# Expert blocks of 96 rows in four column groups, with rows scattered to their places in device memory

## The chip, the cores and the metric

One core of one Trainium2 chip runs the whole program. The metric is the device time of one execution in microseconds (us).

## The reference

One decoder layer in fp32 for 512 prompt rows and 8 x 4 sample rows that attend to a paged cache of 4096 rows each. Attention (two head groups, latent and forgetting) is followed by a mixture of experts: 4 groups of 8 experts, the best group and in it the best two experts for each row, so 544 rows make 1088 visits to 32 experts of width 256. Every row's result is the weighted sum of its two experts' outputs:

```
h2   = modulated rmsnorm(x1)                  # 544 x 1024
for each row: group = argmax, two experts in it, weights w0, w1
y_e  = (silu(h2 @ w_gate[e]) * (h2 @ w_up[e])) @ w_down[e]   # 1024 -> 256 -> 1024
out  = x1 + gate * rmsnorm(w0 * y_e0 + w1 * y_e1)
```

For the reference's inputs the fullest expert is visited by 67 rows, the mean one by 34.

## The kernel before, in words

Five engines run programs of their own and meet at semaphores: PE (matmuls and transposes, into the banks of ps), ACT and DVE (copies out of ps, activations, arithmetic), POOL (indirect DMAs: gathers and scatters) and SP (plain DMAs). All tiles in SBUF have the name "region" in the trace.

The program has these stages:
- Projections of all rows, and attention of the prompt, to 357 us.
- The attention of the sample rows: a loop of eight iterations, one per sample, to 1065 us. POOL gathers pages of latents, rotary keys, keys and values (lines 480 and following: one indirect DMA for 128 rows each) as PE frees the buffers. SP loads the four new rows of the sample at the start of its iteration, vnew and cnew (lines 382 and 383).
- The middle stage, to 1267 us. SP (lines 386 to 415) loads a table, zeroes the eight overflow blocks of y_rows from SBUF (line 388), waits for that, zeroes block_rows (line 391), and loads w_o (line 392), the rows x and the routers. PE multiplies by w_o, the rows are normalized (h2), ACT and DVE copy them out of ps in halves (lines 724 and 1706), two buffers in turn, and SP stores them to h2_rows in device memory (line 415). Router, top two, and on DVE the place of every visit (lines 1770 to 1806): block number and row in the block.
- POOL then builds the lists of rows: ten scatters of row numbers into block_rows (line 523), one for each of five tiles of rows and two visits, then a load of the table back (line 527) and a cast (line 529).
- The expert loop, 32 steps to 1645 us (PE: lines 1252 to 1300). A block holds CAP = 128 rows. POOL gathers an expert's 128 rows from h2_rows into one of two buffers hg (line 480), two steps ahead. Places of a block that no row fills are gathered too. SP loads the three weights of an expert, 1 MB each, into one of four buffers (line 407), when the step four before has done its down product.
- The last stage gathers each row's two outputs from y_rows, adds them, normalizes and stores.

One step of the expert loop on PE is: gate and up (8 matmuls of 128x512, one for each 128 of the 1024), eight transposes of the next expert's rows, the down product of the expert before (4 matmuls of 128x512), two transposes of the activation. fp32 matmuls run as two passes. ACT computes silu from ps (line 736) and copies the outputs out (line 744), and issues their store, 512 KB, to y_rows (line 746). DVE copies the transposed rows (line 1810), multiplies the gate with the up half (line 1819) and copies the transposed activation (line 1813). The column groups of PE are not used apart in this loop; in the attention loop they are: matmuls with 32 columns of weights go to one of four groups.

An expert with more than 128 rows takes further blocks at the end of y_rows behind a branch.

Of the kernel before, what the change touches and what calls it, by code (L numbers as in the profile page):

```python
# [14 lines left out]
I32 = mybir.dt.int32  # L15
# [23 lines left out]
CAP = P  # L39
KB = -(-TOK // CAP)  # L40
NCOL = EXP * KB
OVER = 2 * TOK // CAP
# [61 lines left out]
def moe_constants():  # L104

    p = np.arange(P)
    tab = {}
    tab["token"] = np.arange(NT)[None, :] * P + p[:, None]
    tab["first_row"] = np.tile(CAP * np.arange(EXP), (P, 1))
    tab["first_block"] = np.tile(KB * np.arange(EXP), (P, 1))  # L110
    k, e = 1 + p // EXP, p % EXP
    tab["over_block"] = (KB * e + k)[:, None]
    tab["over_expert"] = e[:, None]
    tab["zeros"] = np.zeros((P, NCOL))
    return side_by_side(tab)
# [26 lines left out]
def layer(nc, a, o, cst, where, h2_rows, block_rows, y_rows, cst2, where2):  # L142
# [3 lines left out]
    with ExitStack() as ctx:  # L146
# [146 lines left out]
        act_s, act_u = sb(F, plus(EW, 4096)), sb(F, plus(EW, 4352))  # L293
        actT = split(sb(2 * P, plus(EW, 4608)), b=P)
        hgT = split(sb(KD * P, HT0), b=P)
        ysb = [sb(D, plus(HT0, D)), sb(D, plus(HT0, 2 * D))]
        pair = [[sb(D, plus(ZF0, D * (2 * q + j))) for j in range(2)] for q in range(2)]
# [5 lines left out]
        tabf = qflat[:, 960:960 + NCOL]  # L303
        tabi = qflat[:, 960 + NCOL:960 + 2 * NCOL].bitcast(U32)
# [3 lines left out]
        placef = split(krT4[:, 0:4 * NT], b=NT)  # L308
        placei = split(krT4[:, 20:20 + 4 * NT], b=NT).bitcast(U32)
        wsel = split(krT4[:, 40:40 + 2 * NT], b=NT)  # L310
        over = krT4[:, 64:64 + P]
        overT, rank, osel = krT4[:, 304:304 + P], krT4[:, 193:194], krT4[:, 280:280 + 2 * OVER]
        ybase = [krT4[:, 432 + EXP * q:432 + EXP * (q + 1)] for q in range(2)]
        olistf = krT4[:, 204:204 + 2 * OVER + 1]
        olisti = krT4[:, 224:224 + 2 * OVER + 1].bitcast(I32)
        ocolf = krT4[:, 250:251]
        ocoli = krT4[:, 251:252].bitcast(U32)
# [3 lines left out]
        y_blocks = y_rows.rearrange("(c p) n -> c p n", p=CAP)  # L321
# [10 lines left out]
        def _(sp):  # L332
# [58 lines left out]
            sp.dma_start(block_rows, C2["zeros"]).then_inc(sem("table_zero"), 16)  # L391
# [33 lines left out]
            flag = sp.value_load(olisti[0:1, 2 * OVER:2 * OVER + 1], min_val=0, max_val=OVER)  # L425
            with sp.If(flag > 0):
                sp.wait_ge(sem("down"), EXP)
                for m in range(OVER):
                    if m:
                        sp.wait_ge(sem("down"), EXP + m)  # L430
                    c = sp.value_load(olisti[0:1, m:m + 1], min_val=0, max_val=NCOL - 1)
                    e = sp.value_load(olisti[0:1, OVER + m:OVER + m + 1], min_val=0, max_val=EXP - 1)
                    load_expert(e, 0, sem("ew_in0"))
                    sp.dma_start(ocolf, block_rows[:, bass.ds(c, 1)], allow_slow_non_contiguous=True).then_inc(sem("ocol_in"), 16)
                    sp.wait_ge(sem("y_taken"), EXP + 2 * m + 2)
                    sp.dma_start(y_blocks[EXP + m], ysb[0]).then_inc(sem("y_out0"), 16)
                    sp.wait_ge(sem("y_out0"), 8 * EXP + 16 * (m + 1))
# [9 lines left out]
        def _(pool):  # L447
# [67 lines left out]
            pool.wait_ge(sem("const2_in"), 16)  # L515
            pool.tensor_copy(placei[:, :, :], placef[:, :, :]).then_inc(sem("placei"), 1)
            pool.tensor_copy(olisti, olistf).then_inc(sem("olist"), 1)
            pool.wait_ge(sem("placei"), 1)
            pool.wait_ge(sem("table_zero"), 16)
            flat_table = block_rows.rearrange("p (n o) -> (p n) o", o=1)  # L520
# [6 lines left out]
            pool.dma_start(tabf, block_rows).then_inc(sem("table_in"), 16)  # L527
            pool.wait_ge(sem("table_in"), 16)
            pool.tensor_copy(tabi, tabf).then_inc(sem("placei"), 1)
            pool.wait_ge(sem("placei"), 2)  # L530
            pool.wait_ge(sem("h2_out0"), 48)
            pool.wait_ge(sem("h2_out1"), 32)
            for n in range(EXP):
                if n >= 2:
                    pool.wait_ge(sem("h_ps"), n - 1)
# [1370 lines left out]
```

## Time and profile before

| what | value |
|---|---|
| device time, three runs | 1722.91 us median (1701.06 to 1725.45) |
| device time of the profiled execution | 1699.54 us |
| span of its core | 1697.7 us |
| granted clock of TensorE, mean | 0.921 |
| busy: PE, DVE, ACT, POOL | 1417.5, 523.5, 309.8, 205.7 us |

The span runs from the first instruction to the last in the trace; the device time has 1.8 us more around it. Starts are counted from the span's beginning. PE is the engine that multiplies, PEld its weight loads. The granted clock is the share of full speed that the chip allowed TensorE. A row of the timeline gives start, duration, engine, line, operation, output and input, and in brackets the idle time before it with what ended it. A row with x16 stands for 16 records merged; of fp32 matmuls each pass has its own record in the chain and the timeline. DMA share is the mean busy share of the core's 16 DMA engines.

### The profile page before, as it was taken

The numbers are of one execution on the slowest core, as the hardware profiler recorded it, in microseconds if no ns is written. First come the engines' busy times: TensorE is split into PE (matmuls) and PEld (weight loads), VectorE is DVE, ScalarE is ACT, GpSimd is POOL, SyncE is SP. The second block draws the span as 40 slices with busy tenths as digits, with TensorE's granted clock in tenths as the row PEclk, the third lists the DMA queues.
The fourth block names the chain that finished last, engine by engine and source line by source line (L and its number), as shares of the span: only waits on it lengthen the run. The fifth ranks groups of instructions, "written<-read, shape, count | busy, mean of one in ns | idle before, by whom it ended". The sixth has DMA issues, their size and how long they took to land.

```text
span 1697.7 us, 25550 instructions
## 1 busy us (share of the span) xinstructions
PE 1417.5 (83%) x10745; PEld 797.3 (47%) x10745; DVE 523.5 (31%) x1252; ACT 309.8 (18%) x658; POOL 205.7 (12%) x231
## 2 busy tenths in 40 slices
PE   4989996579898989898989898596519999999980
PEld 1234443246666666566666565343504444444430
DVE  0031003534444444444343444113331111111115
ACT  2010001023232323232323222013100111111111
POOL 1000000031212121212121210000030000000002
PEclk8989997889999999999999999798559999999995
DMA  9862001074747474847566672820505999999933
GB/s 292 302 233 70 11 0 62 0 308 145 275 173 266 165 277 152 293 166 280 184 252 212 214 250 101 304 103 0 201 27 166 372 371 366 366 372 369 364 128 128
DMA packets 138374, 353.15 MB, mean 208 GB/s; under 512 B 13286, under 2 KB 80950, under 8 KB 120723
## 3 DMA queue, kind: packets, MB, share of 16 engines
q0 software_dynamic: 27472, 177.58, 29.2%
q1 hardware_dynamic: 106188, 157.25, 27.0%
q10 hardware_dynamic: 4608, 16.78, 2.4%
q8 instruction: 82, 1.34, 0.3%
q14 instruction: 24, 0.20, 0.0%
HBM read 323.47 MB, written 28.11 MB: 207 GB/s over the span
## 4 chain that ended last, share of the span: by engine, by line
PE 69%; issue 14%; DVE 8%; DMA 4%; ACT 3%; POOL 1%; SPq 1%; DVEq 0%; ACTq 0%; POOLq 0%
PE ps L779 54%; PE ps L782 15%; DMA region<-in_cache_fox_k_dram,region 1%; DMA region<-in_w_ada_dram 1%; DVE region L1569 1%; DVE ps L1565 1%; DMA region<-y_rows,region 1%; ACT region L657 1%; DVE region L1664 1%; DVE region L1612 1%; ACT region L649 1%; POOL block_rows L523 1%; DVE region L1470 0%; DVE region L1570 0%; DVE region L1862 0%
## 5 line engine op out<-in xcount | busy, mean ns | idle before, releaser
L779 PE MATMUL ps<-region 128*32 128x128 f32 (+11 forms) x8444 | 1121.6, 342 | 106.7 <-ACT region L657 18.4
L779 PEld LDWEIGHTS ps<-region 128*32 128x32 f32 (+5 forms) x8444 | 538.8, 132 | 599.0 <-issue 483.9
L782 PE MATMUL ps<-region 128*128 128x128 f32 (+3 forms) x2301 | 371.2, 291 | 125.6 <-DMA region<-h_rows,region 25.7
L782 PEld LDWEIGHTS ps<-region 128*128 128x128 f32 (+3 forms) x2301 | 266.7, 149 | 252.0 <-issue 172.9
L1536 DVE COPY region<-ps 128x512 f32<-128x512 f32 x128 | 88.5, 692 | 149.3 <-PE ps L782 149.3
L625 ACT ACTIVATE region<-ps 128x512 f32<-128x512 f32 x128 | 76.6, 598 | 307.8 <-PE ps L782 307.8
L480 POOL DMA_INDIRECT region<-in_cache_fox_v_dram,region x64 | 59.9, 936 | 337.0 <-PE ps L779 238.3
L480 POOL DMA_INDIRECT region<-in_cache_fox_k_dram,region x64 | 60.2, 941 | 203.7 <-PE ps L782 127.2
L1819 DVE TENSOR_TENSOR region<-region,ps 128x256 f32<-128x256 f32 x32 | 13.5, 421 | 223.9 <-ACT region L736 223.9
L649 ACT ACTIVATE region<-ps,region 128x128 f32<-128x128 f32 (+3 forms) x64 | 33.8, 528 | 183.4 <-DVE region L1570 99.1
L480 POOL DMA_INDIRECT region<-h_rows,region x32 | 29.9, 934 | 307.7 <-PE ps L782 307.0
L736 ACT ACTIVATE region<-ps 128x256 f32<-128x256 f32 x32 | 12.3, 385 | 256.4 <-PE ps L779 256.4
L744 ACT ACTIVATE region<-ps 128x1024 f32<-128x1024 f32 x32 | 32.8, 1024 | 126.4 <-PE ps L779 126.4
L1810 DVE COPY region<-ps 128x1024 f32<-128x1024 f32 x32 | 39.2, 1225 | 25.2 <-PE ps L782 24.1
L1392 DVE COPY region<-ps 128x512 f32<-128x512 f32 (+2 forms) x10 | 6.7, 671 | 129.4 <-PE ps L779 129.4
L1344 DVE TENSOR_TENSOR region<-ps,region 9x512 f32<-9x512 f32 x12 | 8.1, 679 | 93.7 <-PE ps L779 93.7
L1813 DVE COPY region<-ps 128x256 f32<-128x256 f32 x32 | 13.6, 425 | 75.7 <-PE ps L782 75.7
L1583 DVE RECIPROCAL region<-region 128x1 f32<-128x1 f32 x64 | 10.5, 164 | 85.0 <-PE ps L779 85.0
L1565 DVE TENSOR_TENSOR ps<-ps,region 128x128 f32<-128x128 f32 x64 | 19.2, 300 | 54.5 <-PE ps L779 52.4
L480 POOL DMA_INDIRECT region<-in_cache_fox_logf_dram,region x8 | 7.7, 965 | 227.7 <-DVEq L1496 225.6
L1545 DVE COPY region<-ps 128x512 f32<-128x512 f32 x32 | 22.0, 686 | 25.3 <-PE ps L782 24.1
L630 ACT ACTIVATE region<-ps 128x512 f32<-128x512 f32 x32 | 19.1, 596 | 57.7 <-PE ps L782 57.7
(226 smaller groups left out, 522.8 us busy)
## 6 DMA issues: line engine op xcount, KB each, us to landing
region<-in_w_gate_dram SPq DMA_DIRECT2D x32, 1024.0 KB, 8.6
region<-in_w_up_dram SPq DMA_DIRECT2D x32, 1024.0 KB, 11.3
region<-in_w_down_dram SPq DMA_DIRECT2D x32, 1024.0 KB, 14.3
region<-in_w_ada_dram SPq DMA_DIRECT2D x12, 2048.0 KB, 8.0
y_rows<-region ACTq DMA_DIRECT2D x32, 512.0 KB, 7.5
region<-in_w_in_dram SPq DMA_DIRECT2D x3, 2048.0 KB, 8.1
region<-in_x_prompt_dram SPq DMA_DIRECT2D x2, 2048.0 KB, 17.2
y_rows<-region SPq DMA_DIRECT2D x8, 512.0 KB
```

Of the source, the lines that this page charges most:

```text
L480: pool.indirect_dma_start(out=dst, out_offset=None, in_=rows_, in_offset=bass.IndirectOffsetOnAxis(ap=index, axis=0)).then_inc(done, 16)
L523: pool.indirect_dma_start(out=flat_table, in_=C2["token"][0:rows[t], t:t + 1], in_offset=None, out_offset=bass.IndirectOffsetOnAxis(ap=pla ...
L625: act.activation(kTs[:, (c % 2) * CJ + j % CJ, :], tb, ACT.Copy).then_inc(*took(("k", j)))
L630: act.activation(latTs[c % 2], tb, ACT.Copy).then_inc(*took(("lat", c)))
L649: act.activation(Pp[i % 2][:, 0:n], bank(i % 2, n), ACT.Exp, bias=nm[:, i:i + 1], scale=MLA_SCALE if i % 2 == KIND_M else 1.0, accum_out=p ...
L744: act.activation(ysb[q % 2], ps[:, 2048:3072], ACT.Copy).then_inc(sem("y_taken"), 1)
L779: return pe.matmul(out, l, r, start=start, stop=stop, skip_group_check=True)
L782: return pe.transpose(out, in_, ident[0:in_.shape[0], 0:in_.shape[0]])
L1536: cp(kTs[:, (c % 2) * CJ + j % CJ, :], tb).then_inc(*took(("k", j)))
L1545: cp(latTs[c % 2], tb).then_inc(*took(("lat", c)))
L1565: nxt(tt(sc[:, qb * P:n], sc[:, qb * P:n], C["causal"], ALU.add))
L1810: return cp(hgT.rearrange("p k n -> p (k n)"), ps[:, 0:D])
```

## The change

Blocks shrink from CAP = 128 rows to 96, and the matmuls of an expert are cut to column groups of 32 rows:
- Gate and up: for each 128 of the contraction, groups 0 to 2 hold the three 32-row parts and take 384 of the 512 columns each. Group 3 takes the last 128 columns of the three parts, one after another; its results stand in partitions 96 to 127, beside each other. ACT copies the whole 128x384 out (gu_s), three transposes bring it back to the right partitions, ACT takes silu of the gate from ps and DVE multiplies.
- Down: for each 128 of the contraction, both halves of 384 columns in groups 0 to 2, then the last 256 columns of the three parts in group 3. ACT copies 96x768 out, DVE three pieces of 32x256 (y_edge).
- Rows move to places. hs_rows and y_rows have 4480 rows each (32 x 96, and 11 overflow blocks of 128). POOL scatters the normalized rows themselves, ten indirect DMAs, to hs_rows; h2 has five buffers, h2_rows and its stores are gone, block_rows with its reload too. In the loop POOL loads an expert's rows (rows_load) and scatters its outputs to y_rows with a list (sloti) in which places without a row lie out of bounds, and those move nothing.
- hs_rows and y_rows are filled with zeros from a 128x1024 array in device memory: SP issues two DMAs in each of the sample iterations 0 to 6, 640 rows each. The eight zero stores of y_rows in the middle stage, and the waits there, are gone.

```diff
+CAP = 96
+SIDE = CAP // 32
+GW, DW = 2 * F * SIDE // 4, D * SIDE // 4
+OB = 128
+YROWS = EXP * CAP + OVER * OB
+ZPARTS = 7
...
                 sp.dma_start(cnew[0:NS, :], o["s_ckv"][bass.ds(b, 1), 0].rearrange("b s n -> (b s) n")).then_inc(sem("new_in"), 16)
+                if b < ZPARTS:
+                    for rows_d in (hs_rows, y_rows):
+                        part = rows_d[YROWS // ZPARTS * b:YROWS // ZPARTS * (b + 1), :].rearrange("(c p) n -> c p n", p=P)
+                        sp.dma_start(part, zero_rows.unsqueeze(0).broadcast_to(part.shape)).then_inc(sem("hs_zero"), 16)
             sp.wait_ge(sem("loop_done"), 3)
             sp.dma_start(moe_tab, cst2).then_inc(sem("const2_in"), 16)
-            for m in range(OVER):
-                sp.dma_start(y_blocks[EXP + m], ctab[:, 0:D]).then_inc(sem("c_in"), 16)
-            sp.wait_ge(sem("c_in"), 32 + 16 * OVER)
-            sp.wait_ge(sem("const2_in"), 16)
-            sp.dma_start(block_rows, C2["zeros"]).then_inc(sem("table_zero"), 16)
             sp.dma_start(wo[:, :, :], a["w_o"][0].rearrange("(k p) n -> p k n", p=P)).then_inc(sem("wo_in"), 16)
...
-            for t in range(NT):
-                sp.wait_ge(sem("h2_a"), t + 1)
-                sp.wait_ge(sem("h2_d"), t + 1)
-                sp.dma_start(h2_rows[t * P:t * P + rows[t], :], xn2[t % 2][0:rows[t], :]).then_inc(sem(f"h2_out{t % 2}"), 16)
...
+            pool.wait_ge(sem("hs_zero"), 32 * ZPARTS)
+            pool.wait_ge(sem("h2_a"), NT)
+            pool.wait_ge(sem("h2_d"), NT)
             for t in range(NT):
                 for j in range(2):
-                    pool.indirect_dma_start(out=flat_table, in_=C2["token"][0:rows[t], t:t + 1], in_offset=None,
+                    pool.indirect_dma_start(out=hs_rows, in_=h2r[t][0:rows[t], :], in_offset=None,
                                             out_offset=bass.IndirectOffsetOnAxis(ap=placei[0:rows[t], j, t:t + 1], axis=0)
                                             ).then_inc(sem("scattered"), 16)
             pool.wait_ge(sem("scattered"), 32 * NT)
-            pool.dma_start(tabf, block_rows).then_inc(sem("table_in"), 16)
...
+            def rows_load(n):
+                pool.indirect_dma_start(out=hg[n % 2][0:CAP, :], out_offset=None, in_=hs_rows, in_offset=slot_rows(n),
+                                        bounds_check=EXP * CAP - 1, oob_is_err=False).then_inc(sem(f"hg_in{n % 2}"), 16)
+            for n in range(2):
+                rows_load(n)
             for n in range(EXP):
-                if n >= 2:
-                    pool.wait_ge(sem("h_ps"), n - 1)
-                gather(hg[n % 2], h2_rows, tabi[:, KB * n:KB * n + 1], sem(f"hg_in{n % 2}"))
+                if n + 2 < EXP:
+                    pool.wait_ge(sem("h_ps"), n + 1)
+                    rows_load(n + 2)
+                pool.wait_ge(sem("y_taken"), n + 1)
+                pool.wait_ge(sem("y_edge"), n + 1)
+                pool.indirect_dma_start(out=y_rows, in_=ysb[n % 2][0:CAP, :], in_offset=None, out_offset=slot_rows(n),
+                                        bounds_check=EXP * CAP - 1, oob_is_err=False).then_inc(sem(f"y_out{n % 2}"), 16)
...
             def gate_up(q):
                 for k in range(KD):
-                    l = mm(bank(2), hgT[:, k, :], wgu[q][:, k, :], k == 0, k == KD - 1)
+                    for g in range(SIDE):
+                        mm(bank(2)[HQ * g:HQ * g + HQ, 0:GW], hgT[:, k, HQ * g:HQ * g + HQ], wgu[q][:, k, 0:GW], k == 0, k == KD - 1)
+                    for g in range(SIDE):
+                        l = mm(bank(2)[CAP:P, g * P:(g + 1) * P], hgT[:, k, HQ * g:HQ * g + HQ], wgu[q][:, k, GW:2 * F], k == 0 and g == 0, k == KD - 1)
                 return l
...
+            def down(q):
                 for k in range(2):
+                    for half in range(2):
+                        for g in range(SIDE):
+                            mm(bank(4 + half)[HQ * g:HQ * g + HQ, 0:DW // 2], actT[:, k, HQ * g:HQ * g + HQ],
+                               wdn[q][:, k, half * (DW // 2):(half + 1) * (DW // 2)], k == 0, k == 1)
+                    for g in range(SIDE):
+                        l = mm(bank(4 + g // 2)[CAP:P, g % 2 * F:g % 2 * F + F], actT[:, k, HQ * g:HQ * g + HQ],
+                               wdn[q][:, k, DW:D], k == 0 and g % 2 == 0, k == 1)
+                return l
```

How SP's queue stands at the end of the sample loop and the start of the middle stage, before (out_dram holds the sample's new rows, moe_constants a table):

```order
L382 DMA region<-out_dram 4x512
L383 DMA region<-out_dram 4x128
L386 DMA region<-moe_constants_dram 128x231
L388 DMA y_rows<-region 128x1024 x8
L391 DMA block_rows<-region 128x160
L392 DMA region<-in_w_o_dram 128x8x1024
L395 DMA region<-in_x_prompt_dram 128x4x1024
```

The same place after, with the last iteration that has zero stores and the one without:

```order
L383 DMA region<-out_dram 4x512
L384 DMA region<-out_dram 4x128
L388 DMA hs_rows<-zeros_dram 5x8x16384
L388 DMA y_rows<-zeros_dram 5x8x16384
L383 DMA region<-out_dram 4x512
L384 DMA region<-out_dram 4x128
L391 DMA region<-moe_constants_dram 128x77
L392 DMA region<-in_w_o_dram 128x8x1024
L395 DMA region<-in_x_prompt_dram 128x4x1024
```

Two DMAs, cut 5x8x16384, stand behind the small loads of each of seven iterations, and w_o has moved up to the table.

POOL's program from the routing to the expert loop, before:

```order
L516 CAST region<-region 128x20
L517 CAST region<-region 128x17
L523 DMA block_rows<-region 20480x1 x10
L527 DMA region<-block_rows 128x160
L529 CAST region<-region 128x160
L480 DMA region<-h_rows,region 128x1024 x32
```

And after (L530 is rows_load, L541 the scatter of the outputs):

```order
L512 CAST region<-region 128x10
L513 CAST region<-region 128x32
L514 CAST region<-region 128x12
L521 DMA hs_rows<-region 4480x1024 x10
L530 DMA region<-hs_rows,region 96x1024 x3
L541 DMA y_rows<-region 4480x1024
L530 DMA region<-hs_rows,region 96x1024
L541 DMA y_rows<-region 4480x1024
```

The loads of rows, which stood in a row of 32, now alternate with the scatters of outputs, a load for two experts further on behind the scatter of each expert.

PE's program over one step of the expert loop, before (L779 is the matmul helper, L782 the transpose helper):

```order
L779 MATMUL ps<-region 128x512 x8
L782 MATMUL ps<-region 128x128 x8
L779 MATMUL ps<-region 128x512 x4
L782 MATMUL ps<-region 128x128 x2
L779 MATMUL ps<-region 128x512 x8
```

And after (the helpers are L794 and L797), from the last part of gate and up to the first of the next step:

```order
L794 MATMUL ps<-region 32x384 x3
L794 MATMUL ps<-region 32x128 x3
L797 MATMUL ps<-region 128x128 x8
L794 MATMUL ps<-region 32x384 x6
L794 MATMUL ps<-region 32x256 x3
L794 MATMUL ps<-region 32x384 x6
L794 MATMUL ps<-region 32x256 x3
L797 MATMUL ps<-region 128x128 x3
L794 MATMUL ps<-region 32x384 x3
L794 MATMUL ps<-region 32x128 x3
```

The eight matmuls of gate and up have become 48 on 32-row parts, the four of the down product 18; in the latter the three pieces of the fourth group stand behind the six of both halves.

## Rows read from the trace of the kernel before

**Rows 1.** Windows by stage: columns in the first line, after each stretch its length.

```profile
core 0: us, PE busy (x) PEld busy (x) DVE busy (x) ACT busy (x) POOL busy (x), PEclk, DMA share, GB/s
883.90:972.60 88.70, 80.67 (x1060) 54.94 (x1059) 37.94 (x100) 24.84 (x57) 17.80 (x19) 0.98 0.63 222
883.90:922.00 38.10, 35.31 (x420) 23.71 (x423) 17.30 (x43) 11.42 (x21) 9.36 (x10) 0.96 0.80 288
922.00:942.00 20.00, 18.20 (x254) 12.40 (x247) 8.98 (x19) 6.40 (x17) 0.00 (x0) 1.00 0.14 52
1065.00:1267.00 202.00, 119.21 (x423) 70.29 (x421) 56.48 (x164) 28.22 (x56) 12.76 (x16) 0.73 0.37 128
1267.00:1645.00 378.00, 369.68 (x1088) 179.72 (x1088) 66.18 (x96) 45.07 (x64) 28.91 (x31) 0.98 0.90 321
```

**Rows 2.** The chain that ended last, expert loop: start, length, what.

```profile
1331.92 6.87 PE ps L779 x16
1339.66 3.44 PE ps L779 x8
1343.32 6.87 PE ps L779 x16
```

**Rows 3.** Timeline of PE and its weight loads in the attention loop.

```profile
1000.18 0.43 PE L779 MATMUL ps<-region 128*32 128x128 f32 x8
1000.54 0.66 PE L782 MATMUL ps<-region 128*128 128x128 f32 x4
1001.13 0.43 PE L779 MATMUL ps<-region 128*32 128x128 f32 x8
...
1010.11 0.81 PEld L779 LDWEIGHTS ps<-region 128*32 128x32 f32 x32 [0.17 <-issue]
```

**Rows 4.** DMA queues, 530.5 to 532 us: packets, MB, share of 16 engines.

```profile
q1 hardware_dynamic: 16, 0.01, 2.1%
```

**Rows 5.** Timeline of SP's DMA issues, 528 to 545 us: start, issue time.

```profile
528.79 0.25 SPq L382 DMA_DIRECT2D region<-out_dram  x1
529.08 0.30 SPq L383 DMA_DIRECT2D region<-out_dram  x1
```

**Rows 6.** Timeline of POOL in one sample iteration, with the idle time before each.

```profile
883.91 0.93 POOL L480 DMA_INDIRECT region<-in_cache_mla_latent_dram,region  x1 [1.60 <-PE ps L779]
...
891.25 0.94 POOL L480 DMA_INDIRECT region<-in_cache_fox_k_dram,region  x1 [5.16 <-PE ps L782]
...
905.18 0.94 POOL L480 DMA_INDIRECT region<-in_cache_fox_k_dram,region  x1 [3.50 <-PE ps L782]
```

**Rows 7.** Timeline of the middle stage, all engines.

```profile
1065.14 7.90 SPq L388 DMA_DIRECT2D y_rows<-region  x8
...
1078.05 0.44 SPq L392 DMA_DIRECT2D region<-in_w_o_dram  x1
...
1091.17 9.23 PE L779 MATMUL ps<-region 128*128 128x512 f32 x16 [16.33 <-DMA region<-in_w_o_dram]
...
1204.66 0.60 ACT L724 ACTIVATE region<-ps 128x512 f32<-128x512 f32 x1 [1.94 <-DMA h_rows<-region]
...
1242.51 0.33 DVE L1792 TENSOR_TENSOR region<-region 128x160 f32<-128x160 f32 x1
```

**Rows 8.** Lines by form: shapes, count, busy us, mean ns, idle before.

```profile
L744 ACT ACTIVATE region<-ps 128x1024 f32<-128x1024 f32 x32 | 32.8, 1024 | 126.4 <-PE ps L779 126.4
...
L1813 DVE COPY region<-ps 128x256 f32<-128x256 f32 x32 | 13.6, 425 | 75.7 <-PE ps L782 75.7
...
L523 POOL DMA_INDIRECT block_rows<-region x10 | 9.6, 957 | 3.2 <-issue 3.2
```

**Rows 9.** DMA issues over the whole span: KB each, median us to landing.

```profile
region<-in_cache_fox_k_dram,region POOLq DMA_INDIRECT x64, 6.1
...
region<-h_rows,region POOLq DMA_INDIRECT x32, 7.4
```

More of the change, by code:

```diff
@@ L107, in moe_constants @@
     tab = {}
-    tab["token"] = np.arange(NT)[None, :] * P + p[:, None]
     tab["first_row"] = np.tile(CAP * np.arange(EXP), (P, 1))
[L110 to L114, printed above, removed]
+    tab["over_expert"] = (p % EXP)[:, None]
+    tab["ranks"] = np.tile(OVER - np.arange(OVER), (P, 1))
+    tab["slot"] = CAP * np.arange(EXP)[None, :] + p[:, None]
+    tab["minus_row"] = -1.0 * np.minimum(p, CAP)[:, None]
     return side_by_side(tab)
@@ L139, with layer @@
               + [(kind, i + (kind == "pt")) for i in range(3, 7) for kind in ("po", "pt")] + [("po", 7), "of", "om"])
-def layer(nc, a, o, cst, where, h2_rows, block_rows, y_rows, cst2, where2):
+def layer(nc, a, o, cst, where, hs_rows, y_rows, zero_rows, cst2, where2):
     U = Units(LOOP_UNITS)
@@ L555, in _ @@
                 for j in range(2):
-                    gather(pair[t % 2][j][0:rows[t], :], y_rows, placei[0:rows[t], 2 + j, t:t + 1], sem(f"pair_in{t % 2}"))
+                    gather(pair[t % 2][j][0:rows[t], :], y_rows, placei[0:rows[t], j, t:t + 1], sem(f"pair_in{t % 2}"))
         @block.scalar
@@ L721, in _ @@
                 act.wait_ge(sem("h2_ps"), t + 1)
-                if t >= 2:
-                    act.wait_ge(sem(f"h2_out{t % 2}"), 16 * (t // 2))
-                act.activation(xn2[t % 2][0:rows[t], 0:512], hbank(t)[0:rows[t], 0:512], ACT.Copy).then_inc(sem("h2_a"), 1)
+                act.activation(h2r[t][0:rows[t], 0:512], hbank(t)[0:rows[t], 0:512], ACT.Copy).then_inc(sem("h2_a"), 1)
             act.wait_ge(sem("router_d"), 1)
@@ L758, in _ @@
                 act.wait_ge(sem("y_out0"), 16 * (EXP // 2))
-                for m in range(OVER):
-                    act.wait_ge(sem("gu"), EXP + m + 1)
-                    act.activation(act_s, bank(2, F), ACT.Silu).then_inc(sem("silu"), 1)
-                    act.wait_ge(sem("down"), EXP + m + 1)
-                    if m:
-                        act.wait_ge(sem("y_out0"), 8 * EXP + 16 * m)
-                    for half in range(2):
-                        act.activation(ysb[0][:, half * 512:half * 512 + 512], bank(4 + half), ACT.Copy).then_inc(sem("y_taken"), 1)
+                for n in range(2 * OVER):
+                    act.wait_ge(sem("gu"), EXP + n + 1)
+                    act.activation(gu_s, bank(2, GW), ACT.Copy).then_inc(sem("gu_taken"), 1)
+                    act.wait_ge(sem("a_ps"), EXP + n + 1)
+                    act.activation(act_s[:, :, :], split(bank(3, 2 * P), b=P)[:, :, 0:CAP], ACT.Silu).then_inc(sem("silu"), 1)
+                    act.wait_ge(sem("down"), EXP + n + 1)
+                    if n:
+                        act.wait_ge(sem("y_over"), 16 * n)
+                    y_main(ysb[0]).then_inc(sem("y_taken"), 1)
                 act.drain()
@@ L1288, in step @@
                 pe.wait_ge(sem("h_taken"), n + 1)
+                if not first:
+                    pe.wait_ge(sem("gu_taken"), n)
                 gate_up(q).then_inc(sem("gu"), 1)
@@ L1293, in step @@
                     step_down(n - 1, (q - 1) % 4)
-                pe.wait_ge(sem("act_u"), n + 1)
+                pe.wait_ge(sem("gu_taken"), n + 1)
+                if not first:
+                    pe.wait_ge(sem("a_taken"), n)
                 act_T().then_inc(sem("a_ps"), 1)
@@ L1815, in dve_step @@
-            def dve_step(n, first=False, last=False):
-                dve.wait_ge(sem("silu"), n + 1)
-                if not first:
-                    dve.wait_ge(sem("a_ps"), n)
-                tt(act_u, act_s, bank(2)[:, F:2 * F], ALU.mult).then_inc(sem("act_u"), 1)
+                up = split(bank(3, GW), b=P)
+                tt(actT[:, 0, :], act_s[:, 0, :], up[:, 2, 0:CAP], ALU.mult)
+                return tt(split(actT[:, 1, :], b=HQ), split(act_s[:, 1, :], b=HQ), up[:, :, CAP:P], ALU.mult)
@@ new lines, in y_sides, with y_edge, dve_step @@
+            def y_sides(dst):
+                for g in range(SIDE):
+                    l = cp(dst[HQ * g:HQ * g + HQ, DW:D], bank(4 + g // 2)[CAP:P, g % 2 * F:g % 2 * F + F])
+                return l
+            def y_edge(n, q):
+                dve.wait_ge(sem("down"), n + 1)
+                if not (isinstance(n, int) and n < 2):
+                    dve.wait_ge(sem(f"y_out{q % 2}"), (n - q % 2) * 8)
+                y_sides(ysb[q % 2]).then_inc(sem("y_edge"), 1)
+            def dve_step(n, q, last=False):
@@ L1820, in dve_step @@
                 if not last:
+                    dve.wait_ge(sem("gu"), n + 1)
                     dve.wait_ge(sem("h_ps"), n + 2)
                     rows_in().then_inc(sem("h_taken"), 1)
-                dve.wait_ge(sem("a_ps"), n + 1)
+                if not (isinstance(n, int) and n == 0):
+                    y_edge(n - 1, (q - 1) % 4)
+                dve.wait_ge(sem("silu"), n + 1)
                 act_in().then_inc(sem("a_taken"), 1)
@@ L1902 @@
     cst2 = nc.dram_tensor("moe_constants_dram", table2.shape, _mybir.dt.float32, kind="ExternalInput").ap()
-    layer(nc, ins, outs, cst, where, h2_rows, block_rows, y_rows, cst2, where2)
+    layer(nc, ins, outs, cst, where, hs_rows, y_rows, zero_rows, cst2, where2)
     r = _run(nc, [arrays], core_ids=[0])
```

200 lines of the change are left out of this document (101 added, 99 removed).

## Prediction

> **What bounds the kernel now.** I read the windows by stage first [rows 1]. Their columns are the stretch, its length, the busy time of PE, PEld, DVE, ACT and POOL with instruction counts, the granted TensorE clock, the busy share of the DMA engines, and GB/s. Three stretches meet the change. One of the eight sample iterations takes 88.7 us; PE is busy 80.67 of them, the DMA engines 0.63. That 0.63 is uneven: 0.80 in the first 38.1 us, 0.14 in the 20 us after. The middle stage (1065 to 1267) has PE busy 119 of 202 us, so it is a row of waits. The expert loop (1267 to 1645) has PE busy 369.7 of 378 us at clock 0.98 (the 2.4 GHz level) and DMA at 0.90: PE sets it, with transfers close behind. The chain of waits says the same: one expert is 6.87 + 3.44 us of matmuls plus gaps for transposes, and the next starts 11.40 us later [rows 2].
>
> **Zero stores in the attention loop.** This is the largest term. In iterations 0 to 6 SP issues two DMAs of 640 rows x 4 KB = 2.62 MB each, 5.24 MB an iteration, behind the two small loads of the new rows. Those are at the iteration's very start [rows 5], so the zeros begin in the stretch where DMA is at 0.80. The new transfers are cut 5x8x16384. How is a transfer cut? The two small loads have four rows each, and in the window in which they land their queue shows 16 packets [rows 4]: per load four of data and four that report the end. So the outermost dimension is what is dealt out, and here it is 5. I take it that five of the sixteen DMA engines carry all the zeros, in pieces of 16384 x 4 B = 64 KB.
>
> The rate of one engine: 288 GB/s at share 0.80 is 360 GB/s, over 16 is 22.5 GB/s [rows 1]. Five engines have 1.05 MB each: 46.6 us. The same engines have 0.63 x 88.7 = 55.9 us of gathers, and a gather lands only when its slowest engine is done.
> - If gathers went first: 46.6 + 55.9 = 102.5 us for an 88.7 us iteration, +13.8 us.
> - If the two share evenly: up to 922 the gathers need 0.80 x 38.1 = 30.5 us, at half speed 61 us, +23 us.
> - If every gather packet waits behind a 64 KB piece (2.9 us): an engine has 16 pieces, and the gathers of latents, rotary keys and the first refilled keys (three of 128 rows, 8 packets each) bring more than that, so the first refilled key tile comes after the last zero: 883.9 + 46.6 + 6.1 for the gather [rows 9] = 936.6. It is issued at 891.25 and needed at 905.18, where the last transposes of the keys before it end and release the next gather [rows 6]. That is 31 us late.
> - If all sixteen carry it: 14.6 + 55.9 = 70.5 us, which fits: 0.
>
> After such a stall PE has its whole remaining work in front of it; the quiet 20 us [rows 1] help the DMAs, not PE. I take +25 us, between the even share and the waiting packets: 7 x 25 = +175 us (bounds 0 and +220).
>
> The Trainium skill weighs in, page "DMA: Bandwidth & Descriptors", section "Rules for kernel authors": an outermost dimension of c below 16, as a leading broadcast of c copies, keeps a DMA on at most c engines. The trace agrees as far as it goes (four data packets for four rows); no row shows a large transfer cut so. By the rule the term is +97 to +220 us; without it, about 0.
>
> **Middle stage.** Before, SP issues eight stores of y_rows (7.90 us) from 1065.14, waits for them, and issues w_o at 1078.05; PE idles 16.33 us for it [rows 7]. Afterwards w_o follows the small table directly: about 12.5 us earlier, and what is late next is the mixed rows, about there. The h2 stores and ACT's and DVE's waits for them go (1.94 us idle in one of three) [rows 7]: -3.5. Routing on DVE loses 13 instructions and gains 2, of about 0.33 us each with their issue [rows 7]: -3.9. POOL: ten scatters of token numbers and the table's reload become ten scatters of whole rows, 4.4 MB. An issue costs 0.957 us either way [rows 8] (1.27 with its gap), 12.7 us for ten, and 4.4 MB at 360 GB/s take 12.4 beside it; the last landing takes 4 to 7 us, where the landing and reload took 5: +2. Together -18 us (-22 to -10). The new wait for the zeros is met long before.
>
> **Expert loop, PE.** The idea rests on column groups running together. A pass of 128 columns costs 0.109 us (the gap of 0.87 us between 1338.79 and 1339.66 holds eight transposes) [rows 2]. In the attention the weight loads of 32 such passes on 32-column groups, one ahead of each, go by in 0.81 us [rows 3]; one after another the passes would need 3.5, four at a time 0.87. So four groups run at once. Where four transposes and eight such passes alternate, the period is 0.95 us [rows 3]: 0.436 and 0.22 are work, 0.29 goes to the changes between the two kinds. A 512-column pass is 6.87 / 16 = 0.43 us [rows 2], two passes a matmul. Per contraction step, gate and up: 384 columns in three groups, 2 x 0.32 = 0.645 us, beside three side pieces of 128 in the fourth, also 0.65. Eight steps: 5.2 (was 6.87). Down: two halves, two steps: 2.6 (was 3.44), or 3.4 if the side pieces, which come after both halves in the order, start late. Transposes 0.87 + 0.33; two pairs of changes between transposes and 32-column matmuls at 0.29: 0.58. Sum 9.6 to 10.4 us, against 11.40.
>
> **Expert loop, the rest.** ACT evacuates 96x768 instead of 128x1024 (1024 ns), DVE gains three copies of 32x256, each bounded by 425 ns of a 128x256 [rows 8]; both hide beside PE. Bytes: 3.15 MB of weights, and of the two 0.52 MB moves only the 34 rows of the mean expert (544 x 2 / 32) stay, 0.14 MB each: 3.43 MB against 4.2 MB in 11.40 us, so the floor of the transfers is 9.3 us. But POOL now issues both in one order: the load of rows n+2 stands behind the scatter of n-1, which waits for the outputs of down(n-1). The loop closes through PE: landing L, transposes 0.87, down 2.6, edge copies and semaphores 1.8, scatter's issue 1.27, the load's own start: L + 6.7. The load of rows takes 7.4 us to land beside weights now [rows 9], with a quarter of the rows 2.8 (alone) to 6: 9.5 to 12.7 us. I take 11.25, near the contended end, since DMA share stays high: 32 x -0.15 = -5 us (bounds -58 and +42). End of the kernel: +1 for one more wait.
>
> **Sum**, against the profiled execution (1699.5 us, span 1697.7; 23 us under the median of the runs, 1722.9): 1699.5 + 175 - 18 - 5 + 1 = 1852.5, rounded to 1855 us. By bytes alone the change does not do what its words say: it saves 32 x 0.77 = 25 MB in the experts, and the stores and token tables, and writes 36.7 MB of zeros.
>
> **Rivals.**
> - Gathers go first, the zeros fill gaps. For: 33 us of idle DMA per iteration. Against: the zeros are issued before most of the gathers of the dense stretch. 1699.5 + 97 - 22 = about 1776 us. Chance 0.13.
> - The zeros do not matter, being spread over all engines or over light moments. Then 1699.5 - 18 - 5 + 1 = 1678, and with experts bound by PE (9.6 to 10.4 us) 1625 to 1651. For: 70.5 of 88.7 us if spread. Against: the cut by rows [rows 4]. The zeros tip the sum to slower from 3 us an iteration on (22 / 7), and to slower by over 2% from 8. Chance 0.30: 0.19 for faster by over 2%, 0.11 for within.
> - POOL's order decides the experts: 12.7 us each, +42 us. With free zeros 1725 us. For: one queue holds both moves. Against: with few rows the landing should shorten. Chance 0.04, within 2%.
> - A group's second pass keeps the next group from starting, so that groups overlap only by half: a gate-and-up step 3 x 0.32 + 6 x 0.109 = 1.6 us, eight 12.9, down 2 x (6 x 0.32 + 6 x 0.215) = 6.4, an expert with transposes and changes 21 us, +9.7, and 1990 us with free zeros. For: the program has both passes of a group side by side. Against: 0.81 us [rows 3], where this would take 17 x 0.109 = 1.85. Chance 0.03. The Trainium skill speaks for it, page "TensorE: Matmul & The Clock Gate", section "The mechanism": matmuls start and end strictly in program order. The row disagrees, and the measurement decides.
> - A DRAM-to-DRAM piece moves slower than a gather, which no row shows: each 10% adds 4.7 us an iteration, 33 in all; at half speed 2150 us. Chance 0.03 for over 2000.
> - Overflow: the reference's inputs give the fullest expert 67 rows, under 96 and under 128, so neither kernel takes that branch.
>
> **How the numbers follow.** The forecast has 0.47. Slower by over 2% is it, the first, the fourth and the fifth rival: 0.66; within 2% (what a measurement of this kernel can tell from no change) 0.15; faster 0.19. The likeliest case alone reaches from 1800 (even sharing, experts a little better) to 1960 (waiting packets, zeros 10 to 20% slower). The whole range must reach into the harmless case, whose upper part is 1678: 1660 to 1960.
>
> **What would show it.** In the profile after: an iteration with zeros near 114 us, the eighth, without them, at 88.7; PE waiting for gathers of keys in the first half; the hardware queue carrying 36.7 MB more in large packets. Iterations 0 and 7 of one length would prove the main term wrong. The gap before the first w_o matmul should shrink from 16 to about 4 us. The period of experts tells the rest: 9.6 to 10.4 with PE busy throughout refutes the POOL term, over 12 with PE idle before its transposes, released by the row loads, makes it larger than I take.

## The result, and the profile after

The changed kernel takes 2106.39 us (median of 4 runs, 2103.25 to 2117.43) against 1712.83 for the kernel before in the same runs: ratio 1.239, interval 1.233 to 1.245. It is slower by 394 us. The forecast was slower, 1855 us, in a range to 1960: the direction was right, but the zeros were forecast too small and the experts' term had the wrong sign.

Where the time went is read from five marks in both traces: SP's first load of new rows, its load of the small table behind the loop, the first load of expert rows on POOL, PE's last expert matmuls, the end of the span.

| stretch | before, us | after, us | difference | forecast |
|---|---|---|---|---|
| up to the sample loop | 344.2 | 343.5 | -0.7 | 0 |
| sample loop | 720.5 | 972.9 | +252.4 | +175 |
| middle stage | 201.1 | 181.1 | -20.0 | -18 |
| expert loop | 377.7 | 547.5 | +169.8 | -5 |
| rest | 54.2 | 56.4 | +2.2 | +1 |

The differences sum to 403.7 us, which is the difference of the two profiled spans, 2101.4 and 1697.7.

The windows of the changed kernel by stage show the same; the columns are those of [rows 1]. First a sample iteration with zeros, then the eighth, without, the middle stage, and the expert loop:

```profile
core 0: us, PE busy (x) PEld busy (x) DVE busy (x) ACT busy (x) POOL busy (x), PEclk, DMA share, GB/s
846.04:968.96 122.92, 87.20 (x1060) 58.74 (x1060) 37.99 (x100) 24.84 (x57) 17.81 (x19) 0.82 0.56 203
...
1224.06:1316.42 92.36, 82.17 (x1069) 56.14 (x1069) 40.47 (x112) 24.84 (x57) 13.12 (x14) 0.98 0.49 177
1316.40:1505.00 188.60, 123.41 (x436) 74.36 (x440) 54.10 (x154) 26.84 (x55) 13.55 (x17) 0.74 0.37 128
1505.00:2028.00 523.00, 349.01 (x4350) 274.55 (x4342) 78.43 (x177) 46.55 (x91) 55.62 (x59) 0.80 0.56 184
```

The iteration without zeros, the eighth, takes 92.4 us where the eighth of before took 92.3 (the forecast's 88.7 is that of the second to seventh); those with zeros take 122 to 131. In the expert loop PE is busy 349 of 523 us and the DMA engines 0.56, where before they were at 369.7 of 378 and 0.90: neither is the bound any more, so something waits.

What PE waits for in an iteration with zeros stands in its timeline:

```profile
897.53 1.11 PE L797 MATMUL ps<-region 128*128 128x128 f32 x4 [27.93 <-DMA region<-in_cache_fox_k_dram,region]
...
903.84 0.66 PE L797 MATMUL ps<-region 128*128 128x128 f32 x4
```

The first refilled tile of keys is 27.9 us late; PE goes on 51.5 us after the iteration's start (846.04), and then needs 1.11 us for four transposes that take 0.66 some microseconds later: behind the pause the granted clock is at its lower level, 1.2 GHz. PE is busy 87.2 us in place of 80.7, so 27.9 of waiting and 6.5 of slower work make the 34.2 us by which this iteration is longer (to 0.2). Over the second to seventh iterations the waits for refilled keys and PE's busy time (536.0 us, where the same six took 484.1) are:

```profile
PE ps L797 <- DMA region<-in_cache_fox_k_dram,region: 170.9, 6, 29.5
```

That is 28.5 us of waiting and 8.7 of slower work in the mean iteration, the latter from 4.9 to 15.6. Not all of it stands behind the pause: in the iteration shown the granted clock is 0.78 in the 23.5 us before the pause (0.92 in the kernel before, over the first 20.8 us of its seventh iteration), 0.54 in the 6.5 us behind it, and 0.72 once more from 946 to 952.

The DMA view of one such iteration (597 to 723 us), columns as in [rows 4] and [rows 9]:

```profile
q0 software_dynamic: 2630, 19.45, 43.0%
q1 hardware_dynamic: 106, 5.25, 9.8%
...
region<-in_cache_fox_k_dram,region POOLq DMA_INDIRECT x8, 20.7
region<-in_cache_fox_v_dram,region POOLq DMA_INDIRECT x8, 5.6
...
region<-in_cache_mla_krope_dram,region POOLq DMA_INDIRECT x1, 45.2
```

The hardware queue has 106 packets: 80 pieces of 64 KB, the 8 + 8 of the small loads [rows 4], and 10 more, five for each zero DMA, which fits five DMA engines that each report the end once. Its share is 0.098 x 16 x 126 = 198 us of packet time, 39.5 us for each of five engines, 2.4 us a piece. In the meantime the gathers of keys land after 20.7 us (median of eight) where they took 6.1 (median of 64) [rows 9].

The trace's single packets show the order on those engines. In the iteration of 846.04 never more than five pieces are under way at once; each takes 2.42 to 2.90 us, and the last ends at 895.20, 2.3 us before PE goes on. From 30 to 46 us into each of the six later iterations with zeros, the packets are 30 pieces of 64 KB and 30 to 34 packets of gathers, their reports included: one gather packet, 0.16 us for 4 KB, is let through for each piece.

The chain through the expert loop no longer runs from matmul to matmul as in [rows 2]; every step holds one transfer:

```profile
1649.97 7.52 DMA region<-hs_rows,region
1657.54 1.97 PE ps L797 x8
1659.51 3.68 PE ps L794 x24
1666.74 7.33 DMA region<-hs_rows,region
```

And the timeline of one step shows what the transfer stands behind (L1842 are the edge copies, L407 the weights, L541 the scatter of outputs, L530 the load of rows):

```profile
1646.55 1.31 DVE L1842 COPY region<-ps 32x256 f32<-32x256 f32 x3 [2.51 <-PE ps L794]
1646.59 0.37 SPq L407 DMA_DIRECT2D region<-in_w_gate_dram  x1
...
1647.06 0.53 SPq L407 DMA_DIRECT2D region<-in_w_up_dram  x1
...
1647.68 1.56 SPq L407 DMA_DIRECT2D region<-in_w_down_dram  x1
...
1648.73 0.94 POOL L541 DMA_INDIRECT y_rows<-region  x1 [15.13 <-DVE region L1842]
1649.97 0.96 POOL L530 DMA_INDIRECT region<-hs_rows,region  x1 [0.30 <-issue]
...
1657.54 1.97 PE L797 MATMUL ps<-region 128*128 128x128 f32 x8 [5.30 <-DMA region<-hs_rows,region]
```

The end of a down product frees a weight buffer and an output at once. SP issues 3 MB of weights in the next 3 us; POOL scatters the outputs, then loads the rows. So the rows always travel with the weights, and PE waits 5.3 us for them (6.1 in the mean step). From the first weights issue at 1523.20 to the last at 2001.21 there are 27 steps, 17.7 us each; before, it was 11.40 [rows 2].

In the middle stage the wait for w_o fell from 16.33 us [rows 7] to 3.72, and the load is issued 0.4 us behind the table:

```profile
1316.83 0.43 SPq L392 DMA_DIRECT2D region<-in_w_o_dram  x1
...
1330.29 30.21 PE L794 MATMUL ps<-region 128*128 128x512 f32 x66 [3.72 <-DMA region<-in_w_o_dram]
```

### The profile page after: what moved, and what is told of

It reads as the page before. It is cut to its first block, busy times and chain, and to the rows that moved or that the text cites. A ratio compares the mean times of both kernels' runs of the same rounds, so it can differ in the third digit from the quotient of the medians.

```text
span 2101.4 us, 32765 instructions
## 1 busy us (share of the span) xinstructions
PE 1470.1 (70%) x14233; PEld 936.9 (45%) x14233; DVE 539.0 (26%) x1337; ACT 313.3 (15%) x690; POOL 236.2 (11%) x262
## 4 chain that ended last, share of the span: by engine, by line
PE 48%; DMA 28%; issue 12%; DVE 8%; ACT 2%; POOL 2%; SPq 1%; POOLq 0%; DVEq 0%; ACTq 0%
PE ps L794 35%; DMA region<-in_cache_fox_k_dram,region 15%; PE ps L797 13%; DMA region<-hs_rows,region 12%; DVE region L1842 2%; POOL y_rows L541 1%; DMA region<-in_w_ada_dram 1%; DVE region L1600 1%; DVE ps L1596 1%; DVE region L1695 0%; DVE region L1643 0%; ACT region L663 0%; ACT region L655 0%; POOL hs_rows L521 0%; DMA region<-y_rows,region 0%
## 5 line engine op out<-in xcount | busy, mean ns | idle before, releaser
L794 PE MATMUL ps<-region 128*32 128x128 f32 (+10 forms) x11900 | 1105.3, 367 | 90.3 <-ACT region L663 15.1
L794 PEld LDWEIGHTS ps<-region 128*32 128x32 f32 (+5 forms) x11900 | 642.0, 126 | 497.1 <-issue 391.9
L797 PE MATMUL ps<-region 128*128 128x128 f32 (+3 forms) x2333 | 426.8, 321 | 497.2 <-DMA region<-in_cache_fox_k_dram,region 216.2
L797 PEld LDWEIGHTS ps<-region 128*128 128x128 f32 (+3 forms) x2333 | 301.4, 163 | 621.8 <-DMA region<-in_cache_fox_k_dram,region 188.0
L1833 DVE COPY region<-ps 128x768 f32<-128x768 f32 x32 | 30.7, 958 | 383.0 <-PE ps L797 383.0
L541 POOL DMA_INDIRECT y_rows<-region x32 | 30.2, 942 | 475.9 <-DVE region L1842 467.4
L755 ACT ACTIVATE region<-ps 96x768 f32<-96x768 f32 x32 | 25.8, 807 | 336.8 <-PE ps L794 336.8
L1842 DVE COPY region<-ps 32x256 f32<-32x256 f32 x96 | 41.0, 427 | 96.7 <-PE ps L794 95.8
L740 ACT ACTIVATE region<-ps 128x384 f32<-128x384 f32 x32 | 15.7, 491 | 207.6 <-PE ps L794 207.6
L1614 DVE RECIPROCAL region<-region 128x1 f32<-128x1 f32 x64 | 10.5, 164 | 97.8 <-PE ps L794 97.8
L530 POOL DMA_INDIRECT region<-hs_rows,region x32 | 30.9, 964 | 17.5 <-issue 9.1
```

The source lines that it names most:

```text
L530: pool.indirect_dma_start(out=hg[n % 2][0:CAP, :], out_offset=None, in_=hs_rows, in_offset=slot_rows(n), bounds_check=EXP * CAP - 1, oob_i ...
L541: pool.indirect_dma_start(out=y_rows, in_=ysb[n % 2][0:CAP, :], in_offset=None, out_offset=slot_rows(n), bounds_check=EXP * CAP - 1, oob_i ...
L755: return act.activation(split(dst[0:CAP, 0:DW], b=DW // 2), split(ps[0:CAP, 2048:3072], b=512)[:, :, 0:DW // 2], ACT.Copy)
L794: return pe.matmul(out, l, r, start=start, stop=stop, skip_group_check=True)
L797: return pe.transpose(out, in_, ident[0:in_.shape[0], 0:in_.shape[0]])
L1833: return cp(hgT[:, :, :], split(ps[:, 0:D], b=P)[:, :, 0:CAP])
```

## The experiments

The chain and the waits leave these questions: what in the zeros holds up the gathers (their bytes, the number of engines, the size of the pieces), and what makes a step of the experts long (POOL's order, the weights beside it, or the new matmuls and copies). A kernel without any zeros, expected at about 1845 us, gave no time; the eighth iteration and the kernel before stand in for it.

**Loads ahead of scatters.** The scatter of an expert's outputs moves two places down POOL's queue:

```diff
-            for n in range(EXP):
-                if n + 2 < EXP:
-                    pool.wait_ge(sem("h_ps"), n + 1)
-                    rows_load(n + 2)
+            for m in range(EXP + 2):
+                if m + 2 < EXP:
+                    pool.wait_ge(sem("h_ps"), m + 1)
+                    rows_load(m + 2)
+                if m < 2:
+                    continue
+                n = m - 2
                 pool.wait_ge(sem("y_taken"), n + 1)
```

> The changed kernel, with POOL's queue in the expert loop in another order: the scatter of expert n stands two places later, so that the load of rows n+2 no longer waits behind the scatter of expert n-1. Theory A (the order of POOL's queue sets the expert step): a step falls from about 17 us to 9.6 to 11.5 us, the loop loses 175 to 235 us and the kernel comes to about 1870 to 1930. Rival B (the matmuls on column groups or the copies behind them are slow by themselves): a step stays above 14 us and the kernel above 2010.

Measured: 1889.72 us, ratio to before 1.110 (1.105 to 1.116), 217 us less than the changed kernel. A step takes 10.41 us (27 steps from 1524.05 to 1805.07), the DMA engines are at 1.00 of their share:

```profile
1560.00:1800.00 240.00, 222.51 (x3292) 181.65 (x3285) 60.73 (x138) 34.86 (x69) 43.66 (x46) 1.00 1.00 323
```

Theory A holds: the same matmuls and copies make a step of 10.4 us as soon as the load of rows doesn't stand behind the scatter. The granted clock is back at 1.00 as well, with PE busy 222.5 of 240 us.

**Zeros by rows.** The same bytes, with 640 rows of 4 KB as the outermost dimension:

```diff
-                        part = rows_d[...].rearrange("(c p) n -> c p n", p=P)
-                        sp.dma_start(part, zero_rows.unsqueeze(0).broadcast_to(part.shape))
+                        part = rows_d[...].rearrange("(p c) n -> p c n", p=P)
+                        sp.dma_start(part, zero_rows.unsqueeze(1).broadcast_to(part.shape))
```

> The changed kernel with the same zero bytes in each iteration, but written so that the outermost dimension of each DMA is 640 rows of 4 KB and not 5 blocks. Theory A (few engines carry large pieces, and the gathers wait behind them): the iterations fall from 123 to 131 us to 89 to 95 us, the kernel to 1845 to 1890. Rival B (the bytes written to memory are the load, whatever carries them): iterations stay above 110 us, the kernel above 2000.

Measured: 1874.35 us in one run. The second to seventh iterations take 90.3 us in the mean, and PE waits for no gather in them. Five take 87.8 to 89.1 us; the third takes 98.8, with PE busy 92.7 us at a lower granted clock:

```profile
539.64:638.48 98.84, 92.71 (x1059) 61.50 (x1060) 37.96 (x100) 24.84 (x57) 17.83 (x19) 0.84 0.65 252
```

The expert step stays at 17.8 us. Theory A again: 5.24 MB an iteration aren't the load, the way they are cut is.

**Both edits.**

> Both edits together, the zeros by rows of 4 KB and the loads of rows ahead of the scatters; all work of the changed kernel is kept. If the two terms are independent, the kernel comes to about 1640 to 1690 us, under the kernel before (1713). If the loop is then bound by transfers (weights of 3.1 MB a step), a step is 9 to 10 us; if by PE, 9.6 to 10.4.

Measured: 1660.11 us, ratio 0.978 (0.972 to 0.983): faster, though not clearly by more than 2%. Each edit alone took 217 and 232 us from 2106; together that would be 1658, so the terms are independent. The second to seventh iterations take 88.7 us in the mean, as before; the step takes 10.4 us. The hardware queue of an iteration now has 1328 packets:

```profile
q1 hardware_dynamic: 1328, 5.25, 14.6%
```

That is 1280 rows, 16 for the small loads, and 32 reports: sixteen for each DMA.

**Pieces or engines.** Two kernels change one of the two alone. The first keeps pieces of 64 KB, but makes them the outermost dimension (40 of them); the second keeps five blocks, each of 128 rows of 4 KB, every fifth row:

```diff
+# first
+                        part = rows_d[...].rearrange("(c p) n -> c p n", p=16)
+                        sp.dma_start(part, zero_rows[0:16, :].unsqueeze(0).broadcast_to(part.shape))
+# second
+                        part = rows_d[...].rearrange("(p c) n -> c p n", p=P)
+                        sp.dma_start(part, zero_rows.unsqueeze(0).broadcast_to(part.shape))
```

> The changed kernel with the same zeros in the same pieces of 64 KB, but the outermost dimension of each DMA is 40 pieces, not 5 blocks of 8. Theory A (the number of engines decides: with twice as many, each has half of the zeros): the stall ends about 23 us earlier, the iterations fall from 125 to about 95 to 103 us, the kernel to 1900 to 1960. Rival B (the size of the pieces decides, whatever the engines): the iterations stay above 115 us, the kernel above 2030.

> The changed kernel with the outermost dimension of 5 kept, but each of the five blocks cut into 128 pieces of 4 KB (every fifth row). Theory A (few engines decide, small pieces or large): the iterations stay between 112 and 130 us, the kernel above 1990. Rival B (64 KB pieces in front of the gathers' packets are the harm): packets of 4 KB let the gathers pass, only the floor of the five engines stays, the iterations fall to 95 to 105 us, the kernel to 1890 to 1970.

Measured: 1953.38 us with 64 KB pieces, 1878.24 us with five blocks of 4 KB pieces, one run each. The queue's row in one iteration of the first, then of the second:

```profile
q1 hardware_dynamic: 116, 5.25, 12.1%
```

```profile
q1 hardware_dynamic: 1306, 5.25, 14.4%
```

By the same count (80 or 1280 pieces, 16 for the small loads) the first has ten reports for each DMA, the second five; among the first's single packets up to ten pieces are under way at once. What PE waits for refilled keys in the first is one row over the second to seventh iterations; in the second there is no such row, but one iteration as the third of the run with zeros by rows:

```profile
PE ps L797 <- DMA region<-in_cache_fox_k_dram,region: 70.0, 6, 12.5
```

```profile
540.80:640.37 99.57, 93.81 (x1059) 62.39 (x1060) 37.95 (x100) 24.82 (x57) 17.81 (x19) 0.83 0.69 250
```

With the kernels above, the means of the second to seventh iterations are (the last two columns against the kernel before):

| pieces | reports for each DMA | iteration, us | over 88.7 | PE's wait for refilled keys | more busy time of PE |
|---|---|---|---|---|---|
| 64 KB | 5 | 125.0 | 36.3 | 28.5 | 8.7 |
| 64 KB | 10 | 102.3 | 13.6 | 11.7 | 1.9 |
| 4 KB | 5 | 92.1 | 3.4 | 0 | 3.9 |
| 4 KB | 16 | 90.3 and 88.7 | 1.6 and 0 | 0 | 1.9 and 0 |

The first came out as its theory A said, the second below the range of its rival B. Pieces of 64 KB are the harm: with 4 KB pieces on the same five engines PE waits for no gather. Engines decide how many of the large pieces stand on each, sixteen on five, eight on ten: the wait fell by 16.8 us, where eight pieces of 2.4 us would be 19. Large pieces on all sixteen engines were not run. What the iterations with 4 KB pieces are longer by is busy time of PE at a lower granted clock, in up to four iterations of six; three other runs with 4 KB pieces on sixteen engines have 88.6, 88.7 and 90.3 us. So the 3.4 us can't be put down to the five engines, and what lowers the clock there stays open.

**An eighth of the weights.** The kernel with zeros by rows and POOL's order as changed, in which the weights of the fifth expert on are loaded for 16 of 128 partitions only:

```diff
+                for src, dst in ((wg, wgu[q][0:16, :, 0:F]), (wu, wgu[q][0:16, :, F:2 * F]), (wd, wdn[q][0:16, :, :])):
+                    sp.dma_start(dst, src[bass.ds(e, 1), 0:16].rearrange("e p k f -> (e p) k f")).then_inc(done, 16)
```

> The changed kernel, POOL's order as it was changed, with zeros by rows of 4 KB, and from the fifth expert on only 16 of the 128 partitions of each weight are loaded, so seven eighths of the weight transfers are left out of the expert loop (the later experts multiply by old weights). Theory A (the rows take 8.5 us to land because the three weights are issued just ahead of them): the landing falls to 3 to 4 us and a step from 17.3 to 11.5 to 13 us, with the clock at its upper level. Rival B (the indirect load itself is slow, 96 places of which most are out of bounds): the landing stays above 6 us and a step above 14.5 us.

Measured: 1687.24 us in one run. The rows land in 4.0 us (median of 32; 8.4 in the changed kernel), and a step takes 11.46 us (27 steps from 1283.04 to 1592.50). The chain still passes through the transfer, a shorter one:

```profile
1521.66 2.79 PE ps L798 x24
1527.91 3.79 DMA region<-hs_rows,region
1532.84 2.79 PE ps L798 x24
```

So both things are needed for the long step: the load behind the scatter, and the weights that are issued just ahead of it. The load of 96 places, most of them out of bounds, isn't slow by itself.

**Zeros one iteration later.** With both edits the first iteration took 109.9 us, against 95.9 in the kernel before.

```diff
-                if b < ZPARTS:
+                if b >= NB - ZPARTS:
```

(and the part of rows counted from b - 1)

> As both edits together (zeros by rows of 4 KB, loads of rows ahead of the scatters, 1660 us), but with the zeros in iterations 1 to 7 and not 0 to 6. The first iteration took 110 us there, against 96 in the kernel before, the others 88.6. If that is the zeros meeting other transfers of the start, the kernel loses about 12 us, to 1645 to 1652; if the first iteration is slow for another reason, it stays within 4 us of 1660.

Measured: 1647.61 us, ratio 0.972 (0.965 to 0.978), the fastest kernel of the study with all the work in it. The first iteration is back at 95.7 us, the last, now with zeros, takes 92.3, as in the kernel before. The trace shows what the zeros meet there: with both edits PE waits 20.8 us for gathers of keys in the first iteration, in the kernel before 10.3, and with the zeros one iteration later 9.4.

Its expert loop, early and late:

```profile
1266.90:1360.00 93.10, 89.53 (x1333) 73.47 (x1326) 23.90 (x54) 14.07 (x28) 17.11 (x18) 1.00 0.92 300
1360.00:1560.00 200.00, 182.16 (x2690) 148.38 (x2692) 50.47 (x114) 28.37 (x57) 36.06 (x38) 1.00 0.98 321
```

**The same with an eighth of the weights**, the edit as above.

> The fastest kernel so far (zeros by rows of 4 KB in iterations 1 to 7, loads of rows ahead of the scatters, 1648 us), and from the fifth expert on only 16 of the 128 partitions of each weight are loaded (the later experts multiply by old weights). There a step takes 9.62 us in the first experts, whose weights are there early, and about 10.5 us later, with the DMA engines at 0.98. Theory A (the weights' transfers bound the later steps): all steps fall to 9.6 us, the kernel loses 28 x 0.85 = 24 us, to about 1624. Rival B (the exchange of rows or the copies bound them): steps stay at 10.3 us or more and the kernel above 1640.

Measured: 1628.41 us in one run, 19 us less, and all steps take 9.62 us. (Its sample loop took 7.5 us more than that of the kernel above, with a third iteration of 98.8 us as in the run with zeros by rows; the experts gained the more.)

```profile
1509.19 5.38 PE ps L801 x48
1515.60 2.75 PE ps L801 x24
1518.82 5.38 PE ps L801 x48
```

Theory A: with POOL's order changed PE would do a step in 9.62 us, and the weights hold it to 10.4.

## Why the prediction was right and wrong

- **Zeros, +175 forecast, +252 measured.** The mechanism stands as written: five parts, pieces of 64 KB in front of the gathers' packets, the first refilled keys after the last zero. The stated upper end had PE go on 52.7 us into the iteration; it was 51.2 to 51.7. That this is so near is in part luck: the pieces begin 5 us into the iteration and not at its start, last 44 us and not 46.6, and the keys come 2.3 us behind the last and not 6.1. The step that failed is the choice of +25 us an iteration, between an even share of the engines (+23) and strictly waiting packets (+31). The trace shows the waiting packets, 28.5 us, and on top 8.7 us of slower PE work, which no term held: 34 to 42 us an iteration. The floor for five engines, +13.8, was too high too: with 4 KB pieces on five engines PE waits for no gather at all. Part of that is the rate: 1.05 MB take 39.5 us and not 46.6. The rest I leave open; a share of packet time is evidently no sum of work that excludes other work.
- **The Trainium skill's rule** (page "DMA: Bandwidth & Descriptors", section "Rules for kernel authors"), that an outermost dimension below 16 keeps a DMA on at most that many engines: the count of five reports for an outermost dimension of 5, and never more than five pieces at once, agree (40 and 640 gave 10 and 16 reports). But with small pieces PE waited for no gather on five engines either. What hurt was the size of the pieces together with the few engines, which the rule doesn't say.
- **Experts, -5 forecast (bounds -58 and +42), +170 measured.** The loop through PE, L + 6.7 us, was the right one, and as a rival it had a chance of 0.04 at 12.7 us. The step that failed is L: "2.8 (alone) to 6". I let the landing shrink with the number of rows. It is set by the 3 MB of weights that the same event releases 3 us earlier, and stays at 8.4 us, a little over what the whole 512 KB took before [rows 9]; with an eighth of the weights it is 4.0 us. The other part, 6.7 us, failed mostly by the clock: with PE idle a third of the time, the eight transposes took 1.97 us and not 0.87, the down product 3.7 and not 2.6. Edge copies and semaphores took 2.3 and not 1.8, which is no matter of the clock. In the step shown 7.5 + 9.2 = 16.7 us; with an eighth of the weights, where the granted clock is 0.99, 4.0 + 7.5 = 11.5.
- **The bytes argument failed.** The floor of 9.3 us divides 3.43 MB by the mean rate of before, 4.2 MB in 11.40 us or 368 GB/s; with PE out of the way a step takes 10.4 us. That mean had two kinds of traffic in it. The queues from 1330 to 1600 us in the kernel before (weights, gathers, stores), then the weights' queue from 1360 to 1560 us in the fastest kernel:

```profile
q1 hardware_dynamic: 55595, 74.63, 80.1%
q0 software_dynamic: 3456, 12.58, 11.6%
q10 hardware_dynamic: 3341, 12.18, 11.0%
...
q1 hardware_dynamic: 44086, 59.02, 90.3%
```

Bytes over the packets' time are 345 GB/s for the weights before, 402 and 410 for the rows; most of the rows are gone, and the weights now move at 327. The 3.43 MB at that rate are 10.5 us. The weights bind the step, as the kernels with an eighth of them show; in the kernel before, a packet of 1 KB, as most of the weights' are, took 50 ns in the mean, one of the rows' 4 KB 162.
- **PE, 9.6 to 10.4 us: right**, 9.62 measured. Four groups run at once (in the last run the first four passes of a gate product start within 0.02 us, at 1509.124 to 1509.144), so the rival of groups that overlap only by half (21 us) is out. The Trainium skill's page "TensorE: Matmul & The Clock Gate", section "The mechanism", has matmuls start and end strictly in program order; the half overlap that the prediction read out of it did not come, and whether the ends keep that order isn't shown, since the ends in the trace are modelled.
- **Middle stage, -18: right** (-20.0), w_o's wait as said (3.7, forecast about 4). The end: +1 forecast, +2.2 measured.
- Two small sums of the prediction are off without effect: the first rival's terms add to 1774.5 and not 1776, and 11 instructions of 0.33 us are 3.6 and not 3.9.
- The idea of the change wasn't wrong: with both terms repaired the same tiling is faster than the kernel before by 2.8%, within what the rival of harmless zeros with experts bound by PE had (1625 to 1651), though there the weights and not PE hold most steps.

## What to carry to other kernels

Fill large arrays in device memory in small pieces over many engines: it was the piece of 64 KB, not the bytes, that held up the gathers beside it. In an in-order queue put a load that is needed soon ahead of a store that waits, and ask what else the store's event releases: a transfer that starts with 3 MB of others lands among them. After a pause, price the first work behind it at the lower clock.

## What the runs showed that I had not expected

- How far large pieces hold up what is beside them: sixteen pieces of 2.4 us on an engine, one let through for each gather packet, and PE had the first refilled keys 51.5 us into the iteration.
- PE loses more than the pause: 8.7 us of slower work in the mean iteration, part of it ahead of the pause; over the expert loop, with PE idle a third of the time, the granted clock was 0.80. In two kernels with 4 KB pieces an iteration without any such pause still ran at 0.83 or 0.84 and was 10 us longer.
- Zeros of 36.7 MB cost nothing that can be measured once they are cut by rows and start in the second iteration (88.7 us an iteration in the fastest kernel).
